# Two reorderings in a decoder layer on 8 cores: ScalarE's copies of a transposed group in two halves, and the row table of the attention loaded first

**Profile.** The page is one execution under the profiler, slowest core; times in us unless marked ns, Lnnn a source line. Parts: engine busy times, 40 slices in busy tenths (PEclk is TensorE's granted clock), DMA queues, the critical chain, the costliest instruction groups (busy, mean ns, idle before and its releaser), DMA issues. The chain is left out here.

```text
span 2448.3 us, 55864 instructions; the slowest of 8 cores (2432.4 to 2448.3 us)
## 1 busy us (share of the span) xinstructions
PE 2138.8 (87%) x18326; PEld 1408.0 (58%) x18611; DVE 1165.7 (48%) x2713; ACT 1311.5 (54%) x2062; POOL 719.7 (29%) x617
## 2 busy tenths in 40 slices
PE   6799989857888888888888779999999999999998
PEld 1344444535555555555555447677676676766765
DVE  0365766357655635233341134544545444444444
ACT  1455554436678788888988813333333333333332
POOL 3276562044543423232221241111111111111111
PEclk9899999959899999999999989999999999999999
DMA  9743544143544423231110363000001000000000
GB/s 250 151 138 100 175 119 112 47 102 90 122 88 114 109 56 100 56 69 54 32 62 19 130 207 113 35 30 30 31 36 36 36 36 36 36 36 36 36 19 36
DMA packets 65121, 190.80 MB, mean 78 GB/s; under 512 B 10856, under 2 KB 36912, under 8 KB 61952
## 3 DMA queue, kind: packets, MB, share of 16 engines
q1 hardware_dynamic: 56688, 157.34, 20.1%
q0 software_dynamic: 8160, 29.86, 7.7%
HBM read 172.99 MB, written 61.64 MB: 96 GB/s over the span
## 5 line engine op out<-in xcount | busy, mean ns | idle before, releaser
L971 ACT ACTIVATE m_PT<-m_slot 128x1024 bf16<-128x1024 f32 (+2 forms) x768 | 722.4, 975 | 189.4 <-PE m_slot L880 60.2
L1313 ACT ACTIVATE f_A<-f_ring,pv 128x256 f32<-128x256 f32 x352 | 166.7, 474 | 590.7 <-PE f_ring L1267 590.7
L1336 DVE SCALAR_TENSOR_TENSOR f_t<-f_ring,pv,f_A 128x256 f32<-128x256 f32 x352 | 170.3, 484 | 472.9 <-ACT f_A L1313 472.8
L874 PE MATMUL m_slot<-m_qS,m_ksT 128*128 128x512 bf16 (+3 forms) x1060 | 309.9, 360 | 67.1 <-ACT m_PT L971 45.7
L905 PEld LDWEIGHTS m_sum<-w_V,m_PT 128*128 128x128 bf16 x5424 | 259.4, 99 | 143.8 <-issue 29.1
L905 PE MATMUL m_sum<-w_V,m_PT 128*128 128x65 bf16 x5424 | 291.2, 196 | 26.5 <-DVE m_tmp L1020 18.4
L1250 PE MATMUL f_down<-f_wf,f_act 128*128 128x512 bf16 x1050 | 280.3, 379 | 4.9
L1370 POOL TENSOR_TENSOR f_x1t<-f_x1t,f_tmpd 128x512 f32<-128x512 f32 x40 | 50.8, 1271 | 501.4 <-DVE f_tmpd L1329 501.4
L1086 POOL TENSOR_TENSOR m_acc<-m_acc,m_tmp 128x256 f32<-128x256 f32 x128 | 92.7, 725 | 350.4 <-DVE m_tmp L1020 350.0
L1338 DVE SCALAR_TENSOR_TENSOR f_t<-f_ring,pv,f_t 128x256 f32<-128x256 f32 x352 | 170.2, 484 | 37.1 <-DVE f_t L1336 0.5
L438 PE MATMUL p_big<-p_hT,wcr 128*128 128x512 bf16 x752 | 176.7, 383 | 0.8 <-issue 0.2
(11 more groups left out here) (209 smaller groups left out, 3433.4 us busy)
## 6 DMA issues: line engine op xcount, KB each, us to landing
p_wr<-w_ada SPq DMA_DIRECT2D x8, 2304.0 KB, 10.6
w_ffn_scratch<-w_ffn POOLq DMA_DIRECT2D x22, 768.0 KB, 8.1
early<-x SPq DMA_DIRECT2D x32, 512.0 KB, 7.1
m_xr<-x SPq DMA_DIRECT2D x32, 512.0 KB, 9.9
out<-m_xr SPq DMA_DIRECT2D x32, 512.0 KB, 2.7
f_wf<-w_ffn_scratch SPq DMA_DIRECT2D x18, 768.0 KB, 23.3
f_x1t<-out SPq DMA_DIRECT2D x10, 1024.0 KB, 5.0
out<-f_x1t SPq DMA_DIRECT2D x10, 1024.0 KB, 4.5
```

The costliest lines, as they stand in the source:

```text
L874: m = E.matmul(out=o, lhsT=ksT[:, g, kt * 128:(kt + 1) * 128], rhs=qS[:, h, c0:c1], start=(i == 0), stop=not dg, skip_group_check=True)
L971: E.activation(out=PT[p % 3][:, 0:n], in_=slot[p % len(SLOTB)][:, 0:n], func=AF.Exp).then_inc(s_exp, 1)
L1313: E.activation(out=A0[k % 3][:], in_=ring[place["G", fb, c] % 4][:, 0:TBF], func=AF.Identity, scale=fw(0, c)).then_inc(s_A, 1)
L1336: E.scalar_tensor_tensor(out=tt[k % 3][:], in0=G[:, 1:TBF + 1], scalar=fw(1, c), in1=A0[k % 3][:], op0=ALU.mult, op1=ALU.add).then_inc(s_t ...
```

**Starting point.**

- median of 3 runs: 2447.64 us (2447.08 to 2450.43)
- the profiled execution: 2449.84 us
- its span (slowest core, 6): 2448.3 us; other cores 2432.4 to 2445.9
- PE busy: 2138.8 us (87% of the span)
- ACT / DVE / POOL busy: 1311.5 / 1165.7 / 719.7 us
- mean granted TensorE clock, core 6: 0.966

**Reference program.**

```
score = where(forced, FORCE_SCORE, where(valid, imp, -1.0))   # imp: summed compressed probabilities
_, idx = lax.top_k(score, n_sel)                               # 16 blocks of 64 keys per token
s = (q . k_sel) * scale - slope * dist                         # ALiBi, per head
x = x + g1 * (mixed @ w_out)
```

```
h2 = rms_norm(x, norm2_g) * (1.0 + sc2) + sh2
g_pre = causal_dwconv(h2 @ w_ffn_gate, conv_ffn_w)             # w[0]*g[t-2] + w[1]*g[t-1] + w[2]*g[t]
x = x + g2 * ((silu(g_pre) * (h2 @ w_ffn_up)) @ w_ffn_down)    # D_FF = 2816
```

**Modification.** In the channel stage `mod_h` copies only two of a group's four columns per call. The first call stays where the four copies were, ahead of the tap of chunk 11 (or 14); the second comes behind the SiLU that follows it, and only it frees the bank. In the attention, `qtab` and `ftab` go to the head of SP's list, the row table first; the keys and queries of block 1 come behind them.

```
-                        load_kw(1)
-                        load_qA(1)
-                        E.dma_start(out=ftab[0][:], in_=ftab_d[0]).then_inc(s_ft[0], 16)
-                        E.dma_start(out=qtab[64:128, :], in_=qtab_d).then_inc(s_qtab, 16)
+                        E.dma_start(out=qtab[64:128, :], in_=qtab_d).then_inc(s_qtab, 16)
+                        E.dma_start(out=ftab[0][:], in_=ftab_d[0]).then_inc(s_ft[0], 16)
+                        load_kw(1)
+                        load_qA(1)
                         load_ks(0)
...
-                    def mod_h(fb, i):
+                    def mod_h(fb, i, part):
...
-                        for f in range(4):
+                        for f in (2 * part, 2 * part + 1):
...
-                        d.then_inc(s_hT, 1)
+                        if part:
+                            d.then_inc(s_hT, 1)
...
-                        if c == 11 and fb + 1 < NFB:
-                            mod_h(fb + 1, 0)
-                        if c == 14 and fb + 1 < NFB:
-                            mod_h(fb + 1, 1)
+                        if c in (11, 14) and fb + 1 < NFB:
+                            mod_h(fb + 1, (c - 11) // 3, 0)
                         if k < NFB * NFF:
...
                             E.activation(out=tt[(k - 1) % 3][:], ..., func=AF.Silu).then_inc(s_silu, 1)
+                        if c in (11, 14) and fb + 1 < NFB:
+                            mod_h(fb + 1, (c - 11) // 3, 1)
```

**Forecast.** PE's list plus its waits was taken to bound the channel stage, a chain of waits the attention's start. Copies 17.9 plus row table 5.3, 23.2 us off 2447.64, gave 2424.4 us; own range 2419 to 2430, wider range 2413 to 2434.

**Effect.** New time over old: 0.9908, so faster.

The changed kernel is faster by about 0.9%: the ratio to the kernel before is 0.9908 (95% interval 0.9891 to 0.9926), which on the 2448.81 us that the four runs of before have as their median is 2426.3 us. Of its four runs 2426.25 and 2426.82 us are compared; in the other two, 2574.43 and 2636.26 us, the cores of one die had a granted clock of 0.84 to 0.90 and not 0.97, as in some runs of the kernel before, and they are left out. Forecast were 2424.4 us in a range of 2413 to 2434.

The account below looks back on a forecast made before the run.

Parts of the forecast that it names:

- PE's waits bound the channel stage, 1.16 us a group, and the tap behind the copies sets 0.61 of it: Channel stage: splitting the copies starts the tap 0.61 us earlier in 24 of 30 groups, 17.9 us in all.
- Behind two copies the gate product sets the tap, at t+1.20: Channel stage, t being the first copy's start: the tap moves from t+1.81 to t+1.20, set by gate product 11.
- The second half and the bank cost nothing: Channel stage: the last two copies end near t+3.0, the bank is freed at t+3.1, before up product 12 at t+4.2; cost 0.
- The rest of PE's wait stays, about 0.55 us: Channel stage, gate product 12: PE's wait for f_act falls from 1.16 to about 0.55 us a group.
- The table passes on only 4.0 to 5.3 us of its 14.3, as POOL's w_out steps come next: Attention's start: VectorE starts 14.3 us earlier, POOL then waits for w_out, S scores begin 4.0 to 5.3 us earlier; 5.3 taken.
- The row table at the head lands soon: Attention's loads: issued first, the row table lands before about 491.8 us, when VectorE's first input is there; 502.0 at worst.
- The w_out tile lands no earlier: Attention's loads: the first w_out tile stays SP's eleventh issue, at 490.43 us, and lands at 507.6.
- What starts earlier at 540 us ends earlier: Attention from 540 us on: ACT and PE carry it by turns, so an earlier start ends earlier by as much, 5.3 us.
- the second rival: Attention: gains nothing in the end, through a later w_out tile or gains taken back over 860 us; 2429.7 us, chance 0.15.

Follow-up runs that it names:

- the split alone: Kernel before with only the copies split, the attention's loads left as they were: ratio 0.9931 to the kernel before.
- the series 0, 2, 3, 4: Copies ahead of the tap: none and three (changed kernel edited, ratios 0.9906, 0.9931), two (changed kernel, 0.9908), four (kernel before); blocks 1 to 15: 863.1, 868.3, 863.7, 880.7 us.
- the product-first kernel: Changed kernel with ScalarE's SiLU ahead of copies and tap, and VectorE's product ahead of the two further taps: 2391.23 us, ratio 0.9766 to the kernel before.

**Why the forecast held, point by point.**

- *PE's waits bound the channel stage, 1.16 us a group, and the tap behind the copies sets 0.61 of it.* Shown by the split alone and by the series 0, 2, 3, 4. 17.9 us were forecast; 17.0 came in 28 groups, with about one more in block 0. But the chain from tap to product that the working takes as given is one of lists and not of data: with SiLU and product ahead of the tap the four copies cost nothing.
- *Behind two copies the gate product sets the tap, at t+1.20.* t+1.20.
- *The second half and the bank cost nothing.* The half ends at t+2.89 (t+3.0 forecast), and with four copies behind SiLU the wait at L1271 was still the 0.2 us that it was before.
- *The rest of PE's wait stays, about 0.55 us.* It stayed, at 0.53 in the rows. The reason given, that tap, taps and product take 3.3 us and PE's own work between 11 and 12 2.8, had the second number too large: with no wait at all gate product 12 follows 11 by 2.64 us. The term was read from the end of a matmul's row; start to start the rest was 0.69. And the working says that PE has nothing else to wait for: it lost 0.25 us more ahead of gate product 11. In all some 46 us could be had in blocks 1 to 15 (880.7 to 834.4), where the earlier trace rows show 36.3 in the whole stage. The sum did not need these terms, since the gain was counted in starts.
- *The table passes on only 4.0 to 5.3 us of its 14.3, as POOL's w_out steps come next.* 5.3 in the mean of the cores, and 3.3 to 7.3 core by core, so that the mean meets the forecast to the tenth is chance; POOL waits at L1072 as forecast, till 505.43, which is 23.1 us after SP's first issue (forecast 507.7 - 484.59 = 23.1).
- *The row table at the head lands soon.* 2.5 us, 4.2 at most. What the working had not looked at is ftab: 0.54 us behind, it took 8.1 us, and up to 13.1. Where POOL's first addition waits for it, on four cores, POOL still idles 7.8 to 9.8 us for the w_out tile afterwards, so it cost nothing here; where the w_out steps are late, it is the next one (2.7 us of VectorE's time).
- *The w_out tile lands no earlier.* 488.45 + 16.8 = 505.25, 22.9 us after SP's first issue, against 490.43 + 17.2 - 484.59 = 23.0 before; in the mean of the cores 23.9 and 23.8.
- *What starts earlier at 540 us ends earlier.* The rest of the S blocks took 728.5 us against 729.2. From SP's first issue to the channel stage's first gate product, in the mean of the cores, the six versions with both tables moved and the w_out steps where they were take 938.0 to 941.1 us, the kernel before 947.4 and the split alone 946.7; so the second rival (nothing arrives) is out, though this scatter cannot tell 5 us from 7.

The forecast lies 2 us under the measured 2426.3, in the size of the scatter between runs: as a gain 23.2 us were forecast and 22.5 measured, and the other 1.2 is the time of before, 2447.64 then and 2448.81 with its fourth run.

**What to carry to other kernels.**

When an in-order engine holds up a chain, ask first which finished work stands behind the wait: putting SiLU and product ahead of the tap gave 46 us in blocks 1 to 15 where splitting what stood before the tap gave 17, and made the split needless. A late transfer hides those behind it; list, for each engine's head of the list, all the transfers it meets in turn, and move them together with the work that waits for them. Price a stall of PE from start to start of the matmuls that surround it, not by the idle time in its row.

**What the runs showed of the hardware.**

- The landing time of a transfer followed its place and not its size: the row table's 128 KB took 17.4 us behind seven issues of SP, about as long as the 512 KB of the w_out tile, 17.2, and 2.5 at the head; ftab's 128 KB took 8.1 when issued 0.54 us behind the head, while POOL's transfers for `ksT` (5.6 us for the first of two) were under way. The Trainium skill ("DMA: Bandwidth & Descriptors", Queues, rings and completion order) says that a DMA engine takes turns between the queues that it has work for; these numbers are in keeping with that, but no run here took POOL's transfers away to show it.
- Copies of 128x256 on ScalarE that last 0.56 us follow each other at 0.457, so they overlap by about 0.10; the Trainium skill ("ScalarE: Activation LUTs", What ACT_TABLE_LOAD costs) says that ACTIVATEs back to back overlap by about 93 ns, and the trace agrees.
- With PE busy without a wait (893.98 of 900 us, the product-first kernel) the granted clock of this execution was 1.00, the level of 2.4 GHz, as it was before with PE busy 95% of the stretch:

```profile
1470.00:2370.00 900.00, 893.98 (x6834) 667.41 (x6948) 502.79 (x1069) 377.56 (x843) 170.46 (x130) 1.00 0.10 36
```
